# Two transformer blocks on eight cores: the recurrent heads' value weights applied to a mix of features

### What is the reference?

```python
h = rms_norm(x, g_norm1) * (1 + scale1) + shift1
proj = jnp.einsum('bsd,dn->bsn', h, w_in)
q_sb, k_sb, v_sb, qk_ml, v_ml, o_ml, i_ml, f_ml = jnp.split(proj, cuts, axis=-1)
q_sb, k_sb = rms_norm(q_sb, g_q_sb), rms_norm(k_sb, g_k_sb)        # per head
y_sb = rms_norm(stick_breaking(q_sb, k_sb, v_sb), g_out_sb)
qk_ml = jax.nn.silu(causal_depthwise_conv(qk_ml, conv_w))
q_ml, k_ml = jnp.split(qk_ml, 2, axis=-1)
# without the chunks: weights (q.k) * exp(log_d - max), then  num = weights @ v_ml,
# den = sum(weights), y = num / max(|den|, exp(-max))
y_ml = rms_norm(mlstm(q_ml, k_ml, v_ml, i_ml + b_i, f_ml + b_f), g_out_ml) * sigmoid(o_ml)
x = x + gate1 * jnp.concatenate([y_sb, y_ml], -1) @ w_out
h2 = rms_norm(x, g_norm2) * (1 + scale2) + shift2
x = x + gate2 * peer(h2, w_q_peer, sub_keys, expert_u, expert_v)   # top-16 of 16384 experts, 8 heads
```

### Which lines change?

The value product of the recurrent heads is re-associated. Before: values = (scaled rows + shift) times weights, for 256 tokens, then weighted. After: the own rows' weights first mix the 256 rows of features (`ml_x`), VectorE multiplies by the gain, and the value weights, unsplit in fp32 and read from the raw slab, are applied to that (`numerators`). The shift's part is made by itself (`ml_shift`) and added with the sum of weights (`ml_total`). The stick-breaking heads' values and output come ahead of the recurrent heads'. The tail weights get other places: `w_out` goes into slots 1 and 2 of the split slabs early, the last query slab into two free spots, and the queries run in the order 7, 0, ..., 6.

```diff
-TAIL = [("raw", s) for s in (1, 2, 3, 0)] + [(b, s) for s in (1, 2, 3, 0) for b in ("hi", "lo")]
+QUERY_ORDER = (7, 0, 1, 2, 3, 4, 5, 6)
+TAIL = [(b, s) for s in (1, 2) for b in ("hi", "lo")] + [("raw", 3), ("raw", 0)] + [
+    (b, s) for s in (3, 0) for b in ("hi", "lo")] + [("raw", 1), ("raw", 2)]
...
+            for n in range(S_VSB, S_END):
+                load(n)
+            for n in range(TAIL_OUT):
+                load_tail(n)
             SP.wait_ge(*after("own_columns_made", 1))
             SP.dma_start(gains.rearrange("p s n -> p (s n)"), a["g_out"]).then_inc(sem("output_gains_loaded"), 16)
-            for n in range(S_VSB, S_END):
-                load(n)
-            for n in range(TAIL_OUT + TAIL_QUERY):
+            queries = a["w_q_peer"].rearrange("n p m -> (n p) m")
+            SP.wait_ge(*after("own_residual_loaded", 16 * QUARTERS))
+            for half in range(2):
+                SP.dma_start(first_query[half], queries[(KT - 1) * P:KT * P, half * D:half * D + D]).then_inc(
+                    sem(f"tail_loaded{TAIL_OUT + KT - 1}"), 16)
+            for n in range(TAIL_OUT, TAIL_OUT + 2):
                 load_tail(n)
-                if n == TAIL_OUT - 1:
-                    SP.dma_start(sk.rearrange("p m n -> p (m n)"), a["sub_keys"]).then_inc(sem("sub_keys_loaded"), 16)
+            SP.wait_ge(*after("sb_sums_made", 1))
+            SP.wait_ge(*after("sb_arg_made", 1))
+            SP.dma_start(sk.rearrange("p m n -> p (m n)"), a["sub_keys"]).then_inc(sem("sub_keys_loaded"), 16)
+            for n in range(TAIL_OUT + 2, TAIL_OUT + KT - 1):
+                load_tail(n)
...
-            take(S_VML)
+            take(S_VSB)
             for tb in range(TB):
-                half_products(4, S_VML, 0, tb)
+                half_products(4, S_VSB, 0, tb)
...
-            take(S_VML + 1)
-            for tb in range(TB):
-                half_products(4, S_VML + 1, 1, tb)
+            take(S_VSB + 1)
+            half_products(4, S_VSB + 1, 1, 0).then_inc(sem("sb_v_first_made"), 1)
...
+            half_products(4, S_VSB + 1, 1, 1)
...
+            for k in range(KT):
...
+                for hh in range(ML_H):
+                    ins = mm(ps[of_quarter(hh), 3, S:S + P], cols[:, C_ADA + k:C_ADA + k + 1].to_broadcast([P, OWN]),
+                             value_weights(k)[:, hh * P:hh * P + P], k == 0, k == KT - 1)
+            ins.then_inc(sem("ml_shift_made"), 1)
...
-            take(S_VSB)
-            for tb in range(TB):
-                half_products(6, S_VSB, 0, tb)
...
+            for hh in range(SB_H):
+                for kb in range(TB):
+                    o = sb_place(hh, kb)
+                    ins = mm(ps[of_quarter(hh // 2), 3, (hh % 2) * SB_D:(hh % 2) * SB_D + SB_D], arg[:, o:o + OWN],
+                             vsb[:, kb, hh * SB_D:hh * SB_D + SB_D], kb == 0, kb == 1)
+            ins.then_inc(sem("sb_out_made"), 1)
...
-            for hh in range(ML_H):
+            for kb in range(TB):
+                ins = mm(num[:, ML_D:ML_D + 1], weights_of(kb), ones[:, 0:1], kb == 0, kb == 1)
+            ins.then_inc(sem("ml_total_made"), 1)
+            for k in range(KT):
                 for kb in range(TB):
-                    ins = mm(num[of_quarter(hh)], wml[:, kb, hh, :], vml[:, kb, hh, :], kb == 0, kb == 1)
-            ins.then_inc(sem("ml_numerators_made"), 1)
-            half_products(6, S_VSB + 1, 1, 1)
+                    ins = mm(ps[:, 6 + k // 4, (k % 4) * P:(k % 4) * P + P], ml_x_weights[:, kb, k * P:k * P + P], weights_of(kb),
+                             kb == 0, kb == 1)
+                if k % 4 == 3:
+                    ins.then_inc(sem(("ml_x_first_made", "ml_x_made")[k // 4]), 1)
...
+            def numerators(k):
+
+                PE.wait_ge(*after(("ml_x_first_gained", "ml_x_gained")[k // 4], 1))
+                for hh in range(ML_H):
+                    ins = mm(num[of_quarter(hh), 0:ML_D], ml_x[:, k, hh * OWN:hh * OWN + OWN], value_weights(k)[:, hh * P:hh * P + P],
+                             k == 0, k == KT - 1)
+                return ins
+
+            for k in range(0, KT // 2):
+                numerators(k)
+            PE.wait_ge(*after("sb_mixed", 1))
             PE.wait_ge(*after("ml_max_copied", 1))
+            mixed_turn(0, "sb_mix_transposed")
+            for k in range(KT // 2, KT):
+                ins = numerators(k)
+            ins.then_inc(sem("ml_numerators_made"), 1)
+            PE.wait_ge(*after("sb_mix_turned", 1))
+            out_rows(SB_FEATURES, first=True)
+            stay_warm(3)
             PE.wait_ge(*after("ml_mixed", 1))
             mixed_turn(1, "ml_mix_transposed")
...
+            stay_warm(2)
             PE.wait_ge(*after("ml_mix_turned", 1))
-            out_rows(ML_FEATURES, first=True)
...
+            out_rows(ML_FEATURES, last=True).then_inc(sem("own_projected"), 1)
...
-            hi(S_VML)
...
-            hi(S_VML + 1)
...
-            lo(S_VML + 1)
...
+            def gain_ml_x(half, made, name):
+
+                four = slice(4 * half, 4 * half + 4)
+                DVE.wait_ge(*after(made, 1))
+                DVE.tensor_tensor(ml_x[:, four], ps[:, 6 + half, :].rearrange("p (k n) -> p k n", k=4),
+                                  cols[:, C_G1 + 4 * half:C_G1 + 4 * half + 4].unsqueeze(2).to_broadcast([P, 4, P]),
+                                  ALU.mult).then_inc(sem(name), 1)
...
+            rstd(SB_D, (total_and_first,))
...
+            gain_ml_x(1, "ml_x_made", "ml_x_gained")
+            DVE.wait_ge(*after("ml_numerators_made", 1))
+            V.after()
+            V(DVE.scalar_tensor_tensor(yml, num[:, 0:ML_D], den, ml_shift, ALU.mult, ALU.add))
```

More of the change, by code:

```diff
@@ L119 @@
         (8, 40, ALL_ROWS), (4, 8, ALL_ROWS), (4, 12, ALL_ROWS), (2, ROW_RSTD[FFN], ALL_ROWS),
-        (1, 0, ALL_ROWS), (1, 1, ALL_ROWS), (16, STAT_KSB, ALL_ROWS), (2, STAT_SBQ, ALL_ROWS), (1, STAT_ML, ALL_ROWS),
-        (2, STAT_SBY, ALL_ROWS), (1, STAT_PEER, ALL_ROWS)]
+        (1, 0, ALL_ROWS), (1, 1, ALL_ROWS), (16, STAT_KSB, ALL_ROWS), (2, STAT_SBQ, ALL_ROWS), (2, STAT_SBY, ALL_ROWS),
+        (1, STAT_ML, ALL_ROWS), (1, STAT_PEER, ALL_ROWS)]
 MASKS_AT, ROWS_CLEAR = 2, 10
@@ L181 @@
     "own_products_made": tuple((n, 1) for n in (
[L182 to L184 removed]
+        "own_columns_made", "sb_k_first_transposed", "sb_k_transposed", "ml_q_transposed", "sb_scored", "sb_sums_made",
+        "sb_v_first_made", "ml_arg_made", "ml_max_transposed", "ml_shift_made", "ml_qk_made", "sb_out_made", "ml_total_made",
+        "ml_x_first_made", "ml_x_made", "sb_mix_transposed", "ml_numerators_made", "ml_mix_transposed", "own_projected", "own_squares_summed", "own_transposed")) + (
         ("queries_made_0", 1), ("queries_transposed_0", 1), ("keys_scored_0", 1), ("queries_made_1", 1), ("queries_transposed_1", 1),
@@ L188 @@
         "sb_k_squared", "own_columns_copied", "ml_o_opened", "sb_kT_by_scalar", "sb_share_made", "ml_gate_exp_made",
-        "sb_weights_made", "ml_o_made", "ml_exp_made", "ml_v_copied", "conv_made", "sb_v_copied",
-        "ml_mix_turned", "sb_mix_turned", "own_squared")) + (
+        "sb_weights_made", "ml_o_made", "ml_exp_made", "conv_made", "sb_v_copied",
+        "sb_mix_turned", "ml_mix_turned", "own_squared")) + (
         ("queries_copied_0", 1), ("queriesT_copied_0", 1), ("queries_copied_1", 1), ("queriesT_copied_1", 1), ("gate_exp_made", 2)),
@@ L193 @@
         "sb_k_reduced", "sb_k_normed", "sb_q_normed", "sb_kT_by_vector", "sb_qT_made", "ml_pre_q_made",
-        "ml_gate_rows_made", "ml_max_made", "ml_rows_negated", "sb_keep_made", "conv_in_copied", "sb_arg_made", "ml_v_ones",
-        "ml_exponents_masked", "conv_summed", "ml_max_copied", "ml_weights_made",
-        "ml_mixed", "sb_mixed", "own_residual_made", "own_normed", "own_x_made",
+        "ml_gate_rows_made", "ml_max_made", "ml_rows_negated", "sb_keep_made", "conv_in_copied", "sb_arg_made",
+        "ml_exponents_masked", "conv_summed", "ml_max_copied", "ml_weights_made", "ml_x_first_gained", "sb_mixed", "ml_x_gained",
+        "ml_mixed", "own_residual_made", "own_normed", "own_x_made",
         "experts_chosen_0", "experts_chosen_1", "gate_differences_made_0", "experts_chosen_2", "experts_chosen_3",
@@ L330, in program @@
         hidden_bank = lambda c: 4 if c % 2 else 6
-        vsb, vml = carve(0, TB, 512), carve(1024, TB, ML_H, ML_D + 1)
+        vsb, ml_x = carve(0, TB, 512), carve(1024, KT, P)
         ml_rows = lambda n: carve(2056 + n * S, S, parts=ML_H)
+        ml_shift, ml_total, ml_x_weights = carve(3856, P), small[:, 96:97], xs_of(MIX2)
         fr, le, cumA, on4, em = (ml_rows(n) for n in (0, 1, 2, 6, 5))
@@ L347, in program @@
         pre_q, conv_q = carve(11520, 4, 2 * OWN), carve(16136, 4, OWN)
-        sk = carve(OWN_COLS * KT, 2 * PEER_H, NKEYS)
+        sk = carve(5120, 2 * PEER_H, NKEYS)
         oml, yml = carve(4096, ML_D), carve(4608, ML_D)
-        mix_own, mixed_turned = carve(5120, 2, P), carve(6144, KT, OWN)
```

(121 more changed lines are left out.)

3 lines of the change are left out of this document (1 added, 2 removed).

### Where does the old version spend its time?

The page is one execution under the profiler, slowest core; times in us unless marked ns, Lnnn a source line. Parts: engine busy times, 40 slices in busy tenths (PEclk is TensorE's granted clock), DMA queues, the critical chain, the costliest instruction groups (busy, mean ns, idle before and its releaser), DMA issues.

```text
span 557.6 us, 7992 instructions; the slowest of 8 cores (549.8 to 557.6 us)
## 1 busy us (share of the span) xinstructions
PE 473.3 (85%) x3307; PEld 380.8 (68%) x3307; DVE 382.2 (69%) x596; ACT 213.3 (38%) x287; POOL 53.4 (10%) x56
## 2 busy tenths in 40 slices
PE   6999999999999999999999999999999822333334
PEld 4588788888888999989999999778986510000000
DVE  1774587685876888896787688866962298454444
ACT  1763656636646344443344433655431101000000
POOL 0010400202000000000000000111000053423200
PEclk9899999999999999999999999999999975555555
DMA  7994462245069999999989895996479459999995
GB/s 194 329 338 179 150 227 76 112 190 226 1 191 336 326 327 338 348 341 349 327 304 317 285 336 217 328 339 225 189 223 330 202 169 321 342 344 348 340 336 220
DMA packets 22709, 148.13 MB, mean 266 GB/s; under 512 B 3208, under 2 KB 4488, under 8 KB 5520
## 3 DMA queue, kind: packets, MB, share of 16 engines
q1 hardware_dynamic: 17632, 113.00, 59.2%
q0 software_dynamic: 4752, 33.56, 17.5%
q10 hardware_dynamic: 288, 1.05, 0.8%
HBM read 147.34 MB, written 0.13 MB: 264 GB/s over the span
## 4 chain that ended last, share of the span: by engine, by line
PE 66%; DMA 20%; DVE 7%; POOL 2%; issue 2%; ACT 2%; SPq 0%; DVEq 0%; POOLq 0%
PE psum L544 63%; DMA late_slabs<-in_experts,arena 15%; DMA late_slabs<-in_w_q_peer 3%; PE psum L547 3%; DVE slab_lo L1576 2%; DMA slab_raw<-in_w_in 2%; ACT arena L1401 1%; POOL statistics L517 1%; POOL slab_raw L525 1%; POOL late_slabs L525 1%; DVE arena L1875 0%; DVE statistics L1657 0%; DVE arena L1663 0%; ACT slab_hi L1256 0%; DVE arena L2279 0%
## 5 line engine op out<-in xcount | busy, mean ns | idle before, releaser
L1576 DVE TENSOR_TENSOR slab_lo<-slab_raw,slab_hi 128x2048 fp32r<-128x2048 f32 x59 | 134.1, 2288 | 27.9 <-ACT slab_hi L1256 27.8
L1256 ACT ACTIVATE slab_hi<-slab_raw 128x2048 fp32r<-128x2048 f32 x60 | 114.0, 1909 | 57.6 <-PE psum L544 42.6
L544 PE MATMUL psum<-slab_hi,x_parts 128*128 128x512 f32 x400 | 129.6, 396 | 1.2 <-DVE slab_lo L1576 1.2
L544 PE MATMUL psum<-x_parts,slab_hi 128*128 128x256 f32 x704 | 127.6, 283 | 0.0
L544 PEld LDWEIGHTS psum<-x_parts,slab_hi 128*128 128x128 f32 x704 | 110.4, 192 | 0.8
L544 PE MATMUL psum<-x_parts,slab_lo 128*128 128x256 f32 x352 | 99.6, 283 | 0.0
L544 PEld LDWEIGHTS psum<-slab_hi,x_parts 128*128 128x128 f32 x400 | 75.1, 188 | 18.5 <-issue 3.2
L544 PE MATMUL psum<-slab_lo,x_parts 128*128 128x512 f32 x200 | 78.0, 390 | 0.0
L544 PEld LDWEIGHTS psum<-x_parts,slab_lo 128*128 128x128 f32 x352 | 67.5, 192 | 0.0
L517 POOL TENSOR_TENSOR statistics<-statistics,minus_half 128x2 f32<-128x2 f32 (+4 forms) x15 | 21.0, 1403 | 411.6 <-DVE statistics L1599 182.2
L544 PE MATMUL psum<-slab_raw,arena 128*32 128x256 f32 (+1 forms) x176 | 26.0, 550 | 40.5 <-DVE arena L2268 37.6
(11 more groups left out here) (286 smaller groups left out, 526.1 us busy)
## 6 DMA issues: line engine op xcount, KB each, us to landing
arena<-in_w_ada SPq DMA_DIRECT2D x24, 1024.0 KB, 8.9
slab_raw<-in_w_gu SPq DMA_DIRECT2D x22, 1024.0 KB, 10.0
slab_raw<-in_w_in SPq DMA_DIRECT2D x15, 1024.0 KB, 12.3
slab_raw<-in_w_down SPq DMA_DIRECT2D x11, 1024.0 KB, 10.8
slab_raw<-in_w_out SPq DMA_DIRECT2D x8, 1024.0 KB, 6.0
late_slabs<-in_w_q_peer SPq DMA_DIRECT2D x8, 1024.0 KB, 16.0
arena<-in_w_own SPq DMA_DIRECT2D x4, 1536.0 KB, 12.3
slab_raw<-in_w_mem_kv SPq DMA_DIRECT2D x4, 1024.0 KB, 9.2
```

What stands on the lines that cost most here:

```text
L544: return PE.matmul(out, lhsT, rhs, start=start, stop=stop)
L1256: ACTE.activation(slab_hi[:, slot, :], raw[:, slot, :], ACT.Copy).then_inc(hi_made[slot], 1)
L1576: DVE.tensor_tensor(slab_lo[:, slot, :], raw[:, slot, :], slab_hi[:, slot, :].bitcast(f32), ALU.subtract).then_inc(lo_made[slot], 1)
```

### How fast was the old version?

| | us |
|---|---|
| time before, median of 3 runs (558.80 to 561.12) | 560.52 |
| the profiled execution's own time | 558.94 |
| its span, slowest core (2) | 557.6 |
| spans of the eight cores | 549.8 to 557.6 |
| TensorE busy in the span | 473.3 (85%) |
| VectorE busy | 382.2 (69%) |
| ScalarE busy | 213.3 (38%) |

### What happened to the run time?

The kernel now needs 0.79% less time.

| | before | after |
|---|---|---|
| time, median (runs) | 559.87 us (6) | 555.97 us (6) |
| lowest to highest | 558.70 to 561.12 | 555.47 to 557.04 |
| ratio, 95% interval | | 0.9921 (0.9897 to 0.9944) |
| the profiled execution's own time | 558.94 | 557.04 |
| its span, slowest core (2 both times) | 557.6 | 555.7 |

The account below looks back on a forecast made before the run. The prediction took TensorE's chain of products up to the query projection, before the expert gathers, as the bound. A chain 5.1 us shorter plus 1.4 us of query-weight wait made 6.5 us: 560.5 to 554.0 us, range 551.0 to 559.0.

Parts of the forecast that it names:

- The chain: TensorE's products up to the query projection, before the expert gathers: to end at 426.5 instead of 431.6 us, 5.1 us less.
- The query wait: DMA wait for query weights in the queries: to go because the weights arrive earlier, 1.4 us less.
- The removed products: Two value slabs of the recurrent heads on TensorE, 24 split products each: to go, together about 11 us.
- The added products: New fp32 products on TensorE, 32 shift, 16 mix, 32 numerators: about 4.5 us, 0.13 us per full 128x128 one.
- The convolution: Key convolution, with 4.6 us of VectorE splits gone ahead of it: to end at about 411.4 instead of 412.7 us.
- The sum from the end of the convolution to the end of the projection: Stages after the key convolution: 3.2, 3.5, 3, 2.5 and 2.9 us, so the projection ends at 426.5 us.
- The convolution sets the pace: Ahead of the key products: the key convolution now sets the pace, so the removed 11 us is not all gained.
- The way to a slower kernel: VectorE waits open TensorE gaps, its clock falls before the queries, some 12 us of products double: 566 us; slower 0.09.

Follow-up runs that it names:

- the repeat: The changed kernel, unaltered, timed again in more rounds with a second set of runs, against the kernel before: ratio 0.9905 (0.9891 to 0.9920), 5.3 us.

### Why was the prediction right in the whole, and wrong in its parts?

The forecast was 554.0 us (551 to 559), 6.5 us less: 5.1 from a shorter chain of products up to the output projection, 1.4 from query weights that arrive earlier. Measured were 555.97 us and 4.4 us by the ratio (5.3 in the repeat). Direction, range and the two sources hold; the shares do not. The chain gave 2.2 us, 2.9 less than forecast, and the query weights gave the slow cores up to 3.7 us more. That two misses of opposite sign met is luck.

- *Main cause.* The gain comes from query weights that no longer come late, and only behind that from fewer products. With just one slab of query weights loaded early and used first, and the values computed as before, the kernel took 0.9948 of the time before, 2.9 us less: the slowest core's span fell by 2.9 us in the mean of its runs, and the fastest core's did not move (551.0 and 551.1 us). With the new values and the tail weights as late as before it was not faster at all (1.0022): TensorE reached the queries 2.2 us earlier, then waited for weights until about the same moment as before, and on six of eight cores the clock fell in or behind these waits. With both, 0.9921 and 0.9905. Once the weights are in time, the 2.2 us count.
- *The query wait, forecast at 1.4 us from one core.* The timeline of the slowest core showed 1.4 us in one gap, and 1.6 in the whole stage. But the loss was 0 to 5.1 us by core, from the same stage of all eight, and the metric is the slowest core. Here the step was too small.
- *The removed products, forecast at 11 us.* Right: the two value slabs took TensorE 11.1 us (397.83 to 403.30 and 404.40 to 410.06 us), and are gone.
- *The added products, forecast at 4.5 us for shift, mix and numerators, and 0.13 us for one of 128x128.* This step failed: the three take 7.6 us, 8.1 with the sum of weights, and one product of the mix 0.24 (16 in 3.82 us; 8 in 2.03 when half the mix was left out, and the projection then ended 1.3 us earlier). The forecast had divided a row of warming products, made only to keep TensorE busy, by its count of 14, but the program issues 7 there; an fp32 product is two rows in this view. The Trainium skill, "FP8 and Floating Point Precision", section "TensorE Precision Notes", has true fp32 as four passes through the array. The trace agrees with that price: an fp32 product of 128 columns takes 0.24 us, about as much as an fp32r product of four times as many columns (0.23 us, 24 of 512 columns in 5.5 us).
- *The convolution, forecast to end 1.3 us earlier since VectorE loses two splits of 2.3 us.* This step failed too: counted from the copy of the core's own residual, it ended after 45.0 us, before the change after 45.1. The freed time became waits of VectorE for TensorE: 1.05 us for transposed keys, and 3.48 us because the transposes of the own queries stood in TensorE's program behind the first recurrent-key products. With these transposes moved ahead of them the wait of 3.48 us vanished, VectorE's subtraction waited for the sums as forecast, and the convolution and, on seven of eight cores, the projection ended 1.07 us earlier.
- *The sum from the end of the convolution to the end of the projection, forecast at 15.1 us.* It measured 16.7 on the slowest core: SiLU and key products 4.1 (forecast 3.2), stick-breaking output and mix of features 5.5 (3.5), scaling and numerators 2.3 (3.0), normalising 1.9 (2.5), turning and the last half of the projection 3.0 (2.9). These 1.6 us and the 1.2 us by which the convolution ended later than forecast account, up to rounding, for the 2.9 us that the chain fell short.
- *The convolution sets the pace.* Right in the main, in the program as it is: with seven eighths of the shift's products left out the projection ended no earlier (61.76 to 61.77 us after the residual copy, 61.76 to 61.78 with them) on the three cores whose clock stayed full. In the trace it is VectorE up to an operation ahead of the convolution's last four steps, and behind it ScalarE, whose table load for the SiLU ends 0.7 us after the convolution. Shortening these four steps alone was not tried.
- *The way to a slower kernel, gaps that take TensorE's clock down.* It did not happen in the change, whose largest new gap is 1.27 us and whose clock stays at 1.00 from 370 us to the end of the queries. It is real, though: with the shortened shift the clock fell behind a gap of 1.74 us on five of eight cores, to 0.50 from 415 to 420 us on two of them (the lower of the two levels, 1.2 GHz), and the projection ended 3.1 to 4.7 us later there. And the kernel before had it already: on one core the clock fell to 0.50 behind a wait of 3.10 us for query weights. The shift, free work in that place, keeps TensorE busy as well.
- *Left open.* The stretch from VectorE's first maximum, with which the choice of experts starts, to the end was longer in both profiles of the change (means 113.6 and 114.1 us, before 112.5). Most of that seems to be the one profile of before. Over the runs of the second set the mean span of the eight cores fell by 3.3 us (554.97 to 551.64), and by 1.4 us with the early query slab alone (555.72 to 554.34); up to the first maximum the cores gained 3.7 and 1.5 us in the mean of the profiles. By that estimate the last stretch gave back some 0.4 us and nothing. Whether earlier gathers collide more among the cores was not tried.

### What carries over to other kernels?

When two things end a stage, here products and weights that arrive, find which one ends last on every core, not on the profiled one: in this kernel shortening the other gave nothing until that one was moved, and then it counted. Look for slots that a removed step leaves free, and fill the DMA queues in a stretch where they idle. Price a product by the program's count, not by the count of rows, and before booking time saved on an engine, look at what it will then wait for.

### What did the runs show of the hardware?

A short gap can cost more than it lasts, and not on every core. In the kernel with the shortened shift TensorE worked for 6.8 us at a granted clock of 1.00 and then waited some 1.74 us. On three cores nothing happened; on five the clock fell, and the next 16 products of the mix took up to 6.42 us in place of 3.82. With the transposes of the own queries moved ahead in the changed kernel, a gap of some 0.72 us stood in that place on all eight cores, and the clock fell on one. In the changed kernel, with 1.27 us at another place, it fell on none. In the kernel before, waits of 0.83 to 2.48 us for query weights left it at 1.00 on four cores, and one of 3.10 us was followed by 0.50 on a fifth. The Trainium skill, "TensorE: Matmul & The Clock Gate", section "What's actually happening", has two levels for this clock, 1.2 and 2.4 GHz, by how busy the engine has been. The trace agrees: on the core with the gap of 0.72 us the granted clock is 0.50 in every microsecond from 415 to 419 us, and 1.00 again from 419.5 us.
